# More of the weighted expert rows added up by VectorE in SBUF instead of TensorE in PSUM

### Which function is being tuned?

```python
def one(xb):                                    # xb: 128 tokens x 1024, two such tiles
    ...
    best, pos = lax.top_k(cand, PEER_TOPK)      # 8 heads x 16 picks = 128 per token
    eidx = jnp.take_along_axis(cidx, pos, axis=-1)
    g = jax.nn.softmax(best, axis=-1)
    act = jax.nn.gelu(jnp.einsum('thkd,td->thk', expert_u[eidx], xb).astype(jnp.float32), approximate=False)
    return jnp.einsum('thk,thkd->td', (g * act).astype(xb.dtype), expert_v[eidx])
```

### What does the change do?

The picks that VectorE adds are chosen anew: 42 in the first tile (of picks 28 to 127) and 43 in the second (of picks 158 to 247), 85 in all. In the first 20 picks of a unit it is every fourth, in the rest of a unit, and in the whole last unit (224 on), two of three. TensorE and the diagonals of ScalarE serve the 171 others. ACC is begun anew in the second tile, and is joined to the residual of its tile at picks 148 and 149 and at picks 252 and 253.

```diff
--- before.py
+++ after.py
@@ -306,7 +306,10 @@
         UNIT = PICKS // 4
         AHEAD = 214
         QAT = (60, 76, 92, 104)
-        ADDED = [n for n in range(UNIT, PICKS) if n % UNIT >= 21 and n % 3]
+        CLOSED = (PICKS + 20, 2 * PICKS - 4)
+        ADDED = [n for lo, hi in ((28, PICKS), (CLOSED[0] + 10, CLOSED[1] - 4)) for n in range(lo, hi)
+                 if (n % UNIT % 4 == 3 if n % UNIT < 20 and n < 7 * UNIT else n % 3)]
+        opened = [min(n for n in ADDED if n // PICKS == i) for i in range(2)]
         added = {n: j for j, n in enumerate(ADDED)}
         summed = {n: j for j, n in enumerate(n for n in range(2 * PICKS) if n not in added)}
         LAG = 3
@@ -2079,18 +2082,18 @@
                 dve.wait_ge(sem("weighted"), j + 1)
                 dve.wait_ge(sem(f"v_row{n % NV}"), 16 * (n // NV + 1))
                 dve.drain()
-                if j == 0:
+                if n in opened:
                     ts(ACC, row, w, None, ALU.mult).then_inc(sem("v_added"), 1)
                 else:
                     stt(ACC, row, w, ACC, ALU.mult, ALU.add).then_inc(sem("v_added"), 1)
 
-            def add_sum(half):
+            def add_sum(i, half):
 
                 e = slice(half * 512, half * 512 + 512)
                 dve.drain()
                 tt(PROD[:, e], ACC[:, e], MODB[:, 3, e], ALU.mult)
                 dve.drain()
-                tt(X[:, 0, e], X[:, 0, e], PROD[:, e], ALU.add)
+                tt(X[:, i, e], X[:, i, e], PROD[:, e], ALU.add)
 
             for step in enumerate(search(0)):
                 if step[0] == 13:
@@ -2151,8 +2154,8 @@
                 if n - LAG in added:
                     add_row(n - LAG)
                 for half in range(2):
-                    if n == PICKS + 20 + half:
-                        add_sum(half)
+                    if n - half in CLOSED:
+                        add_sum(CLOSED.index(n - half), half)
                 if m == PICKS - 1:
                     dve.drain().then_inc(a_free if i else d_free, 2)
                 next(coming, None)
```

### Where does the old version spend its time?

How to read it: one execution, slowest core, us unless ns; L and a number is a source line. 1 busy time by engine, 2 the same in 40 slices (tenths; PEclk the granted TensorE clock), 3 DMA queues, 4 the chain that set the end, 5 groups by cost and what they waited for, 6 DMA issues and landing times.

```text
span 1820.3 us, 18793 instructions
## 1 busy us (share of the span) xinstructions
PE 1616.9 (89%) x6170; PEld 973.1 (53%) x6170; DVE 902.4 (50%) x2168; ACT 549.0 (30%) x1499; POOL 575.6 (32%) x595
## 2 busy tenths in 40 slices
PE   7998889886877677768969999999999999999998
PEld 2544464443444222223325877777774678677774
DVE  1477677777686867465442564211223345321122
ACT  2233334443434343324331253211111344211111
POOL 0000037777777777757740012100000002100000
PEclk9999999998989899989999999999999999999999
DMA  9846149999999999999994220744440521264410
GB/s 347 301 158 245 64 157 406 409 409 396 407 400 409 402 408 409 409 402 400 409 404 162 93 93 1 252 156 158 139 174 24 186 93 47 91 237 157 151 47 23
DMA packets 170232, 438.53 MB, mean 241 GB/s; under 512 B 12292, under 2 KB 58532, under 8 KB 170005
## 3 DMA queue, kind: packets, MB, share of 16 engines
q0 software_dynamic: 81824, 299.99, 42.1%
q1 hardware_dynamic: 88310, 137.33, 21.6%
HBM read 436.23 MB, written 1.05 MB: 240 GB/s over the span
## 4 chain that ended last, share of the span: by engine, by line
PE 54%; DMA 18%; DVE 10%; POOL 9%; issue 5%; ACT 3%; DVEq 2%; ACTq 0%; SPq 0%; POOLq 0%
DMA arena<-in_expert_u,indices 16%; PE psum L1127 15%; PE psum L1138 6%; PE psum L894 5%; POOL arena L1256 5%; POOL arena L1251 4%; DVE arena L2149 3%; PE psum L835 2%; PE psum L1148 2%; PE psum L818 2%; PE psum L438 2%; PE psum L1116 2%; PE psum L1098 2%; PE psum L923 2%; PE psum L520 2%
## 5 line engine op out<-in xcount | busy, mean ns | idle before, releaser
L804 PE MATMUL psum<-arena 128*128 128x512 f32 x468 | 265.3, 650 | 144.5 <-ACT arena L1522 143.3
L2149 DVE CUSTOM_DVE_ANT_0 arena<-arena,psum 128x1024 f32<-128x1024 f32 x224 | 273.5, 1221 | 191.8 <-DMA arena<-in_expert_u,indices 181.4
L1127 PE MATMUL psum<-activations_T,weight_ring 128*128 128x256 f32 x1280 | 279.2, 379 | 0.0
L1256 POOL DMA_INDIRECT arena<-in_expert_v,indices x256 | 252.5, 986 | 81.5 <-issue 68.9
L1251 POOL DMA_INDIRECT arena<-in_expert_u,indices x256 | 245.9, 961 | 98.2 <-issue 57.6
L1127 PEld LDWEIGHTS psum<-activations_T,weight_ring 128*128 128x128 f32 x1280 | 243.0, 190 | 39.8 <-issue 7.6
L805 PE MATMUL psum<-arena 128*128 128x512 f32 x468 | 250.6, 618 | 0.0
L804 PEld LDWEIGHTS psum<-arena 128*128 128x128 f32 x468 | 76.8, 194 | 309.9 <-ACT arena L1522 280.5
L2394 DVE SCALAR_TENSOR_TENSOR arena<-psum,small,arena 128x254 f32<-128x254 f32 (+1 forms) x176 | 76.8, 477 | 322.2 <-ACT arena L1672 319.0
L1206 POOL TENSOR_TENSOR small<-small 128x1 f32<-128x1 f32 (+4 forms) x29 | 30.4, 1050 | 557.0 <-DVE small L2266 210.5
L1510 ACT ACTIVATE activations_T<-activations_T 128x1 f32<-128x1 f32 x256 | 51.9, 203 | 376.7 <-DVE activations_T L2149 376.5
(11 more groups left out here) (400 smaller groups left out, 2054.1 us busy)
## 6 DMA issues: line engine op xcount, KB each, us to landing
weight_ring<-in_ffn_w_in SPq DMA_DIRECT2D x44, 1024.0 KB, 7.6
weight_ring<-in_w_in SPq DMA_DIRECT2D x15, 2048.0 KB, 13.0
weight_ring<-in_w_ada SPq DMA_DIRECT2D x12, 2048.0 KB, 11.1
arena<-in_ffn_w_out POOLq DMA_DIRECT2D x22, 1024.0 KB, 5.3
weight_ring<-in_w_out SPq DMA_DIRECT2D x6, 2048.0 KB, 8.3
weight_ring<-in_w_pq SPq DMA_DIRECT2D x4, 2048.0 KB, 12.5
weight_ring<-in_w_in SPq DMA_DIRECT2D x2, 2080.0 KB, 8.0
arena<-in_expert_u,indices POOLq DMA_INDIRECT x256, 9.9
```

Source lines behind the costliest of these rows:

```text
L804: mm(o0, DIAG[:, j % ND, :], VROWS[n % NV][:, 0:512], start=m == 0, stop=last)
L1127: ins = mm(o[:, wh * SEQ:(wh + 1) * SEQ], w[:, k, wh * 256 + g * P:wh * 256 + (g + 1) * P], XTP[:, k, :], start=k == 0, stop=k == KT - 1)
L1256: nc.gpsimd.indirect_dma_start(VROWS[g % NV], None, a["expert_v"], bass.IndirectOffsetOnAxis(ap=where, axis=0)).then_inc(sem(f"v_row{g % N ...
L2149: ttr(out=DOTJ[n >= UNIT], in0=UROWS[n % NU], in1=h2, scale=1.0, scalar=0.0, op0=ALU.mult, op1=ALU.add, accum_out=DOT[:, i, m:m + 1]).then ...
```

### What were the times without the change?

| | |
|---|---|
| time, median of 3 runs | 1822.82 us (1822.29 to 1824.65) |
| the profiled execution | 1822.06 us, span 1820.3 us, mean granted TensorE clock 0.973 |
| busy share: TensorE, VectorE, ScalarE, GpSimd | 89%, 50%, 30%, 32% |
| L804 and L805, TensorE | 468 + 468 matmuls, 650 and 618 ns each |
| L2149, VectorE, dot product | 256, 1221 ns each |
| L1256 and L1251, GpSimd, issue of a gather | 256 + 256, 986 and 961 ns each |
| expert gathers, in the span from about 257 to 945 us | 512 KB each, median 9.9 us from issue to landing |

### Did it help?

The edit hardly moved the run time (+0.18%).

The changed kernel takes 1827.68 us (median of 20 runs, 1821.44 to 1832.21), the kernel before 1824.53 us (median of 21, 1821.24 to 1826.81). The ratio is 1.0018, 95% interval 1.001 to 1.0027: some 3.2 us slower, a third of the forecast rise. The forecast said 1832.4 us, with a range of 1823.5 to 1843.

What follows compares the result with a forecast made beforehand. The prediction took the DMA engines to bound the gathers, with GpSimd hardly able to make up held issues: 1822.8 us plus 9.6 us for 64 new additions gives 1832.4 us, between 1823.5 and 1843.

Steps and rivals of the forecast that it cites:

- forecast rise: Whole kernel: 64 new VectorE additions at 0.15 us each cost 9.6 us, from 1822.8 to 1832.4 us.
- the DMA engines set the pace: While expert rows are gathered: 1.05 MB per row at 410 GB/s takes 2.56 us, which bounds the kernel.
- the relief of TensorE: During the gathers: TensorE, busy 11.64 of 15 us, isn't the limit; removed matmul pairs free time nobody waits for.
- the strongest way to the other side: During the gathers: earlier expert_v release regains some 4 us, queue depth hides the additions: 1819 us; chance of faster 0.07.
- an addition stretches an issue beside it: GpSimd during the gathers: an issue beside a VectorE addition took 1.78 us, the one before it 0.95 us.
- the low rates of before: First-tile additions meeting the next search: 394 and 389 GB/s cost 1.3 us; 388 GB/s later cost 0.8 us.
- the price of an addition at the end of the kernel: Gathers: each VectorE addition costs 0.11 to 0.18 us; at 0.15 us the 64 new ones cost 9.6 us.
- VectorE's own time: During the gathers: 64 more additions of 1.28 us, 82 us in all, some beside the top-16 search.
- closing sum of the second tile: At the second tile's close: some 2 us of VectorE work.
- The load of w_in: Tail behind the gathers: it goes on through this 16.74 us load, unchanged.

### Why the direction was right and the size three times too large

**Main cause.** The change made the kernel 3.2 us slower (1824.53 to 1827.68 us), for the most part (2.3 of 3.0 us in the gathers) because VectorE's additions hold up GpSimd while it issues the gathers. An addition reads two tensors from SBUF, the expert_v row and the running sum. A gather's issue that starts 0.1 to 1.1 us after the addition's start ends 0.82 us after the addition's end, instead of after 0.95 us of its own. What the 512 issues took beyond 0.95 us each rose from 13.9 to 29.0 us, and the time from the first dot product to the last (the gather time) from 682.0 to 685.0 us. When the additions took their second operand from PSUM, still with 1280 ns each on VectorE, the issues' excess was 4.3 us and the gather time 682.7 us. In the four stretches of 15 us up to 630 us where the changed kernel had fallen to between 365 and 400 GB/s, this one moved 408 or 409. With four buffers for expert_u rows in place of five, where the effect is clear of the scatter, the additions cost 7.5 us (1824.72 to 1832.18 us), and with the operand in PSUM the time was 1824.86 us. The Trainium skill says this in "SBUF — State Buffer", section "Who interferes with whom": a VectorE instruction with two SBUF inputs contends with a GpSimd instruction that reads SBUF, as its second input comes through the read interface that both share. The trace agrees for the indirect gathers, whose indices lie in SBUF: 59 of 83 additions held an issue, and none did with one operand in PSUM.

**That the DMA engines set the pace and the relief of TensorE is worth nothing** was right. With TensorE freed of the 85 rows and VectorE's additions cut to one column, the kernel took 1824.60 us against 1822.57 us beside it. What the prediction called the strongest way to the other side, expert_v buffers that come free earlier, did occur (from 340 to 940 us GpSimd's waits for TensorE fell from 9.9 to 3.4 us), but it gained nothing where the gathers already moved 410 GB/s.

**That an addition stretches an issue beside it** was right, and the trace of before showed it with 1.78 us against 0.95. That the low rates of before (394 and 389 GB/s, later 388) come from it was right too: with the operand in PSUM the same stretches moved 409 GB/s.

**The step that failed is the price of an addition at the end of the kernel.** The prediction took 0.11 to 0.18 us for each from these stretches of low rate, and multiplied 0.15 us by 64 to get 9.6 us. The count was one off, which matters little: the kernel before gives VectorE 22 rows and not 21 (ScalarE writes 234 diagonals for the 256 rows), so 63 are new. The price was three times too large. Measured, it is at most 3.2 us / 63 = 0.05 us. The hold-up itself is larger than the price that was taken: the issues took 515.2 us in all after and 498.4 before, 16.8 us / 63 = 0.27 us per new addition. Two things stand between it and the end:

- GpSimd had idle time. From 340 to 940 us it was idle before its issues for 156.7 us before and for 145.6 us after: 11.1 us of the longer issues went there. The prediction set GpSimd's 2.50 us per row beside the DMA's 2.56 us and concluded that it could hardly catch up. But 0.06 us per row is 15 us over 256 rows. From the first issue of a gather to the last 678.4 us passed before and 683.9 us after, so only 5.5 of the 16.8 us were left.
- The gathers in flight are a reserve. The last dot product came 11.4 us after the last issue before and 9.0 us after; that took another 2.4 us and leaves the 3.0 us of gather time. From the issue of an expert_u gather to its dot product 11.3 us passed at pick 224 before, and 10.1 us after. At pick 96, in the first tile, it was 8.1 us before and 6.0 us after, and there the rate fell (365 GB/s from 510 to 525 us). One buffer fewer of five raised the price from 3.0 to 6.3 us of gather time.

So the stretches that the price was taken from are where additions are paid for most, in the first tile, and a price from them doesn't hold for all 63. From pick 64 to the end of the first tile GpSimd never waited for a buffer, before or after, so there it had no idle time to give. Moving the operand to PSUM gave back 1.9 us in the first tile and 0.3 in the second with five buffers, 6.1 and 0.4 us with four. From 765 to 940 us, in the second tile, GpSimd was busy for 8.6 us more after the change and the gathers moved 407 GB/s, no less than the 405 before.

**VectorE's own time**, which the prediction feared where VectorE is busy for 13.23 of 15 us, cost nothing to be seen: with an operand in PSUM and all 83 additions in place the gather time was 682.7 us with five buffers, and 682.5 us with four. The closing sum of the second tile can't be told from the scatter. The load of w_in behind the last gathers took 16.65 us, after 16.74 before, as forecast.

**What stays open.** How much of the 3.2 us the held issues make with five buffers isn't settled. The 2.3 us of gather time that went with the operand in PSUM take in what the 21 additions of the kernel before cost already. The gather times of single profiles scatter by about 1 us, and medians of different jobs by some 2 us. With the operand in PSUM the kernel was still 2.3 us slower in the median than the kernel before beside it, and freed of the rows with the additions cut to one column 2.0 us, within its interval. Two things in their profiles have another cause than held issues, and it wasn't found. First, the second tile: from its first dot product to its last the kernel before took 342.4 us, the changed one 344.5, but the one with the operand in PSUM 344.2 and the one with one-column additions 344.1 as well. From 735 to 750 us the rate was 410 GB/s before, 381 after and still 389 with the operand in PSUM. Second, the start: in the profiles of the changed kernel and of the six made from it the gathers began 0.5 to 5.2 us later than in the two of the kernel before (257.7 us), ahead of anything that the change touches. In six of the seven the granted clock of TensorE was at 1.2 GHz at about 46 us, where it wasn't in those two. The difference of 3.0 us in the gathers doesn't contain this second part.

### What carries over to other kernels?

Before work goes to VectorE beside a GpSimd that issues indirect gathers, look at its operands: here two inputs from SBUF held up the issues, and with one of them in PSUM they didn't (29.0 us of excess against 4.3). Don't price a hold-up by its worst stretch times its number: take the idle time of the engine that is held, beyond the gap that it always has between two issues, and how long a gather has been in flight when it is needed, and count only what exceeds both. And where the gathers already moved 410 GB/s, relief of TensorE was worth nothing.

### What did the runs show of the hardware that was not expected?

- The hold depends on the order, not on the overlap. In all kernels whose additions read two operands from SBUF, issues that began 0.10 to 1.11 us after an addition's start ended 0.81 to 0.83 us after its end. Issues that began before the addition, or up to 0.09 us after its start, took their 0.95 us. Where such an issue began 0.03 to 0.09 us after the addition's start, it was the addition that grew, from 1285 ns to between 1292 and 1342 ns; with the operand in PSUM it stayed at 1280. The Trainium skill's "SBUF — State Buffer", section "Who interferes with whom", has it that the order of issue decides who is blocked; the trace agrees, with the border 0.1 us after the addition's start.
- The 256 dot products are nearly as long as the additions (1221 ns) and read one operand from SBUF and the other from PSUM. With the additions' operand in PSUM as well, the 512 issues had 4.3 us of excess in all.
- With fewer matmuls TensorE's granted clock fell: over 765 to 940 us 0.96 before and 0.77 after, of the full 2.4 GHz, with stretches at 1.2 GHz between the matmul pairs. With the additions in place but all 256 rows kept on TensorE it was 0.97. A matmul of L807 took 735 ns in the mean, where L804 had 650. No cost of it can be told: with the additions cut to one column the clock was 0.73 there, and the gather time 683.1 us.
